# Second gate-row load in two parts at chunks 64 and 71, masks at chunk 52, early halves behind side work

**Trace summary.** How to read it: one execution, slowest core, us unless ns; L and a number is a source line. 1 busy time by engine, 2 the same in 40 slices (tenths; PEclk the granted TensorE clock), 3 DMA queues, 4 the chain that set the end, 5 groups by cost and what they waited for, 6 DMA issues and landing times.

```text
span 573.3 us, 7519 instructions; the slowest of 8 cores (565.9 to 573.3 us)
## 1 busy us (share of the span) xinstructions
PE 489.0 (85%) x3092; PEld 240.8 (42%) x3092; DVE 175.2 (31%) x332; ACT 142.5 (25%) x252; POOL 66.1 (12%) x93
## 2 busy tenths in 40 slices
PE   2999997998999999779999999999957666656757
PEld 2899833863586443245553333333212221122212
DVE  3877835516656750574411200000000000000000
ACT  4837326525832151501012101000000000000001
POOL 1098701000303100322000000000000000000000
PEclk9999999999999999887888888888899999999999
DMA  8999879979837998999979999999999999999995
GB/s 251 309 317 336 277 202 250 342 241 296 292 143 270 317 339 260 345 344 340 293 247 306 344 345 342 348 340 312 342 341 348 344 341 318 340 345 347 345 340 163
DMA packets 28178, 175.71 MB, mean 306 GB/s; under 512 B 3024, under 2 KB 5616, under 8 KB 8560
## 3 DMA queue, kind: packets, MB, share of 16 engines
q1 hardware_dynamic: 27424, 173.44, 90.9%
q10 hardware_dynamic: 720, 1.79, 1.3%
HBM read 174.94 MB, written 0.28 MB: 306 GB/s over the span
## 4 chain that ended last, share of the span: by engine, by line
DMA 50%; PE 36%; DVE 8%; ACT 4%; issue 1%; SPq 0%; ACTq 0%; DVEq 0%
DMA landing<-in_weights 26%; PE main L1280 10%; DMA hi_landing<-in_weights 8%; DMA late_landing<-in_weights 8%; DMA spare_landing<-in_weights 5%; PE main L1273 5%; PE main L1275 5%; PE main L1274 4%; PE side L1298 4%; DMA buf<-gate_rows 3%; DVE gdn_k L1076 2%; DVE ring L910 1%; PE main L1286 1%; PE main L1298 1%; DVE gdn_v L1076 1%
## 5 line engine op out<-in xcount | busy, mean ns | idle before, releaser
L952 DVE TENSOR_TENSOR mix<-q_sq 128x256 f32<-128x256 f32 x16 | 6.8, 425 | 236.0 <-ACT q_sq L830 236.0
L1280 PE MATMUL main<-landing,mix 128*64 128x512 f32 x248 | 69.2, 667 | 10.6 <-DMA landing<-in_weights 9.3
L1280 PE MATMUL side<-landing,h_own 128*64 128x512 f32 x216 | 56.1, 660 | 14.5 <-DMA landing<-in_weights 14.5
L1273 PE MATMUL main<-w_hi,h_hi 128*128 128x512 f32 x128 | 53.1, 415 | 14.9 <-DVE ring L910 10.7
L837 ACT ACTIVATE tok<-side,rstd 128x512 f32<-128x512 f32 x16 | 11.0, 688 | 182.1 <-PE side L1280 182.1
L1275 PE MATMUL main<-w_hi,h_lo 128*128 128x512 f32 x128 | 51.4, 401 | 0.0
L1274 PE MATMUL main<-ring,h_hi 128*128 128x512 f32 x128 | 51.3, 401 | 0.0
L1280 PE MATMUL main<-landing,h_own 128*64 128x512 f32 x200 | 49.7, 601 | 0.0
L910 DVE TENSOR_TENSOR ring<-landing,w_hi 128x1024 fp32r<-128x1024 f32 x32 | 40.1, 1256 | 25.1 <-ACT w_hi L635 24.9
L1280 PE MATMUL side<-late_landing,h_own 128*64 128x512 f32 x120 | 30.4, 642 | 8.8 <-DMA late_landing<-in_weights 8.8
L1280 PEld LDWEIGHTS side<-landing,h_own 128*64 128x64 f32 x216 | 15.7, 148 | 52.1 <-issue 40.4
(11 more groups left out here) (284 smaller groups left out, 593.0 us busy)
## 6 DMA issues: line engine op xcount, KB each, us to landing
landing<-in_weights SPq DMA_DIRECT2D x92, 1024.0 KB, 15.0
late_landing<-in_weights SPq DMA_DIRECT2D x28, 1024.0 KB, 15.2
hi_landing<-in_weights SPq DMA_DIRECT2D x21, 1024.0 KB, 15.3
spare_landing<-in_weights SPq DMA_DIRECT2D x12, 1024.0 KB, 15.2
landing<-in_weights SPq DMA_DIRECT2D x14, 512.0 KB, 11.1
landing<-in_w_kv SPq DMA_DIRECT2D x8, 272.0 KB, 5.3
buf<-in_x_t SPq DMA_DIRECT2D x4, 512.0 KB, 10.9
buf<-gate_rows SPq DMA_DIRECT2D x2, 512.0 KB, 11.7
```

The source lines that it names most:

```text
L952: dve.tensor_tensor(hid[:, f % 2], relu, relu, ALU.mult).then_inc(hid_ready, 1)
L1273: pe.matmul(o, hi, w_h, start=k == 0, stop=False)
L1280: return pe.matmul(tiles(bank, CT)[rows], left, raw(c)[:, j * CT:(j + 1) * CT], start=first, stop=last)
```

**Starting point.**

| what | value |
|---|---|
| time, median of 3 (lowest to highest) | 572.64 us (572.34 to 575.51) |
| the profiled execution: its time, span of its slowest core (7) | 575.07 us, 573.3 us |
| spans of cores 0 to 7 | 568.2, 565.9, 567.0, 570.2, 569.7, 565.9, 571.9, 573.3 us |
| mean granted TensorE clock, cores 0 to 7 | 0.981, 0.991, 0.987, 0.985, 0.984, 0.976, 0.933, 0.936 |
| busy on core 7: PE, DVE, ACT, POOL | 489.0, 175.2, 142.5, 66.1 us |
| moved by DMA on core 7 | 175.71 MB, mean 306 GB/s |
| second load of the gate rows (2 x 512 KB) | issued at 211.4 and 211.8 us |
| ScalarE's wait for it | 7.69 us, until 229.45 us |
| VectorE L1240 then, 128x256 | starts at 230.92 us, takes 1.95 us |

**Computes.**

```python
beta = jax.nn.sigmoid(beta_logit)
g = -jnp.exp(A_log) * jax.nn.softplus(a_logit + dt_bias)
bc, gc = chunk3(beta), jnp.cumsum(chunk3(g), axis=-1)
diff = gc[..., :, None] - gc[..., None, :]
decay = jnp.where(tril, jnp.exp(jnp.where(tril, diff, 0.0)), 0.0)
k_beta = kc * bc[..., None]
A = jnp.where(strict, einsum('bhncd,bhnsd->bhncs', k_beta, kc) * decay, 0.0)
T = jnp.eye(C) + A
w = triangular_solve(T, k_beta * jnp.exp(gc)[..., None])
u = triangular_solve(T, vc * bc[..., None])
qk = jnp.where(tril, einsum('bhncd,bhnsd->bhncs', qc, kc) * decay, 0.0)
...                                  # scan over chunks with state
x = x + concat(y_A, y_B, y_C) @ W_out
x = x + relu(RMSNorm(x) @ W_up)^2 @ W_down
```

**Modification.** The second recurrence's beta rows are loaded at chunk 64 into two free places (columns of `buf[5]` and `q_sq[0]`), its decay rows at chunk 71; before, both were loaded at chunk 86 into `buf[0]` and `buf[3]`. VectorE's product of beta rows and keys is two instructions for `i = 1`. C_PACK goes from chunk 36 to 52. The halves made at chunks 34, 36, 38, 58, 60 and 62 come behind the side work of their chunk on ScalarE and VectorE, as those of chunks 8 to 31 did.

```diff
--- before.py
+++ after.py
@@ -138,7 +138,7 @@
     SMALL = [l for l in range(1, LEVELS) if 2 ** l <= DVE_BLOCK]
 
     PACKED = [l for l in SMALL if 2 ** (l + 1) <= DVE_BLOCK]
-    C_PACK = 4 * CPB + 4
+    C_PACK = 6 * CPB + 4
     DIAG = 4 + len(PACKED)
 
     EARLY = 4 * CPB
@@ -161,7 +161,10 @@
 
     A_ROWS = A_KV + 8
     ROWS_OUT, ROWS_BACK = 40, 44
-    ROWS_AT = GDN_START[0] + 24
+    ROWS_AT = GDN_START[0] + 9
+    BETA_ROWS_AT = GDN_START[0] + 2
+    BETA_SPLIT = [slice(2 * CT, 4 * CT - 2), slice(4 * CT - 2, 4 * CT)]
+    SPREAD = [32, 80]
     DECAY_AT = [GDN_START[0] + 1, GDN_START[0] + 28]
     DECAYED_AT = [DECAY_AT[0] + 2, GDN_START[1] + 1]
 
@@ -184,6 +187,10 @@
     def gdn_steps(i, c):
 
         return [s for s in range(1, GDN_STEPS) if gdn_at(i, s - 1) == c]
+
+    def ahead_of_side(c):
+
+        return c < CPB or (c >= EARLY and BLOCKS[c // CPB][0] in WHOLE if c < NBLK * CPB else False)
 
     def splits_at(c):
 
@@ -423,6 +430,8 @@
             return t.rearrange("p (b c) -> p b c", c=DVE_BLOCK).unsqueeze(1).to_broadcast(
                 [P, CT, P // DVE_BLOCK, DVE_BLOCK])
 
+        beta_rows = [buf[5][:, 2 * P:2 * NB], q_sq[0][:]]
+
         def part(l):
             return buf[1][:, (l % 2) * NB:(l % 2 + 1) * NB]
 
@@ -595,7 +604,7 @@
                 h4 = slice(4 * i, 4 * i + 4)
                 units = 2 * CT
                 rows = tiles(buf[0][:], units)
-                pool.wait_ge(gate_spread, 32 * (i + 1))
+                pool.wait_ge(gate_spread, SPREAD[i])
 
                 pool.wait_ge(gdn_eg, i + 1)
                 pool.tensor_tensor(rows, rows, over(upper_add[:], units), ALU.add).then_inc(gdn_rm, 1)
@@ -699,16 +708,20 @@
                     act.wait_ge(gate_dve, 14)
                     act.activation(kdecay[:], kdiff[:], ACT.Exp).then_inc(gate_act, 1)
 
+                if c == BETA_ROWS_AT:
+
+                    act.wait_ge(gdn_sum, 2)
+                    for t, units in zip(beta_rows, (BETA_SPLIT[0], BETA_SPLIT[1])):
+                        rows = rows_dram[1, units].rearrange("u t -> (u t)")
+                        act.dma_start(t, rows.partition_broadcast(P)).then_inc(gate_spread, 16)
                 if c == ROWS_AT:
 
                     act.wait_ge(gdn_QKT, 1)
-                    act.wait_ge(gdn_MT, 2)
-                    for w, t in enumerate((buf[0], buf[3])):
-                        rows = rows_dram[w, 2 * CT:4 * CT].rearrange("u t -> (u t)")
-                        act.dma_start(t[:], rows.partition_broadcast(P)).then_inc(gate_spread, 16)
+                    rows = rows_dram[0, 2 * CT:4 * CT].rearrange("u t -> (u t)")
+                    act.dma_start(buf[0][:], rows.partition_broadcast(P)).then_inc(gate_spread, 16)
                 for i in range(2):
                     if c == DECAY_AT[i]:
-                        act.wait_ge(gate_spread, 32 * (i + 1))
+                        act.wait_ge(gate_spread, SPREAD[i])
                         if i:
 
                             act.wait_ge(gdn_v1ps, i)
@@ -880,7 +893,7 @@
             for c in range(CHUNKS):
                 if c < CPB - AHEAD:
                     piece(c + AHEAD)
-                if c < CPB or c >= EARLY:
+                if ahead_of_side(c):
                     for o in splits_at(c):
                         hi_of(o)
                 if CPB // 2 <= c < CPB // 2 + NCB:
@@ -891,7 +904,7 @@
                     act.wait_ge(rstd_ln, 1)
                     act.activation(rstd[:], rstd[:], ACT.Exp, scale=-0.5).then_inc(rstd_ready, 1)
                 side_work(c)
-                if CPB <= c < EARLY:
+                if not ahead_of_side(c):
                     for o in splits_at(c):
                         hi_of(o)
             for n in range(NHB):
@@ -1152,10 +1165,18 @@
                     dve.wait_ge(gdn_rs, 2 * i + 2)
                     dve.tensor_tensor(flat(q_t[:]), flat(q_t[:]), half[1][:, 0:OW], ALU.mult).then_inc(gdn_qn, 1)
                 if s == 4:
-                    dve.wait_ge(gate_spread, 32 * (i + 1))
+                    dve.wait_ge(gate_spread, SPREAD[i])
                     dve.wait_ge(gdn_kn, i + 1)
                     dve.wait_ge(gdn_qn, i + 1)
-                    dve.tensor_tensor(buf[3][:], buf[3][:], flat(k_t[:]), ALU.mult).then_inc(gdn_kb, 1)
+                    if i == 0:
+                        dve.tensor_tensor(buf[3][:], buf[3][:], flat(k_t[:]), ALU.mult).then_inc(gdn_kb, 1)
+                    else:
+
+                        dve.wait_ge(gdn_MT, 2)
+                        n = 6 * P
+                        dve.tensor_tensor(buf[3][:, 0:n], beta_rows[0], flat(k_t[:])[:, 0:n], ALU.mult)
+                        dve.tensor_tensor(buf[3][:, n:2 * NB], beta_rows[1], flat(k_t[:])[:, n:2 * NB],
+                                          ALU.mult).then_inc(gdn_kb, 1)
                 if s == 5:
                     dve.wait_ge(gdn_vT, i + 1)
                     dve.tensor_tensor(tiles(buf[6], units), tiles(side_ps(0), units), along(flat(beta[:, h4]), P),
```

**After the run.** The edit hardly moved the run time (-0.35%).

Over 20 executions the changed kernel takes 570.78 us against 573.76 us before; the ratio is 0.9965, 95% interval 0.9952 to 0.9978, which is 2.0 us of 573.8. The times are medians of all executions and the ratio is of the fast ones alone, without those in which the cores of one die were slowed; so it isn't the quotient of the two times. With both kernels on a second chip it was 572.05 against 574.48 us, ratio 0.9961 (0.9947 to 0.9975).

The account below looks back on a forecast made before the run. TensorE's order of chunks was taken to set the pace on the slowest core, the weight stream following; 3.7 - 2.6 + 1.3 - 0.1 = 2.3 us, plus a little for a warm clock, took 572.6 to 569.9 us, range 565.5 to 573.5.

Parts of the forecast that it names:

- three terms on TensorE's path: Masks leaving chunk 36 (3.7 us off), masks coming back at chunk 52 (2.6 us on), gate rows moved earlier (about 1.3 us off).
- The wait of 4.28 us ahead of chunk 40 falls by 3.7 us.: Block 3's third convolution step, freed of masks and side work, ends near 94.7 us; TensorE's wait at chunk 40 loses 3.7 us.
- a little for a clock that stays warm: Ahead of chunk 40 TensorE's clock stays warm; an unsized little on top of the 2.3 us sum.
- At chunk 52 the masks cost 2.6 us in full.: Masks again stand ahead of a third convolution step, at 132.41 us, with TensorE's awaited copy behind; 2.6 us come back.
- strongest way to slower: Idle closed at chunk 40 brings TensorE's lower clock before 237 us, for another 30 us of work; about 576 us, slower chance 0.11.
- At chunk 96, 1.3 us go.: On core 7 earlier gate rows shorten the ScalarE and VectorE chain to the copy TensorE awaits 3.37 us; about 1.3 us go.
- The split of the beta product: Splitting VectorE's beta product costs a fixed part of one instruction, about 0.1 us.
- 1 MB of gate rows: Rows move from a full DMA stretch to one with free time; worth about 3 us to stream-bound cores, not in the sum.

**Why the forecast held, and which of its steps did not.**

The forecast was 569.9 us, 565.5 to 573.5, a gain of 2.3 us from three terms on TensorE's path. The kernel took 570.78 us, 2.0 us or 0.35% less than before. That the sum fits is luck, as its parts do not: up to 282 us TensorE on cores 0 to 3 gained nothing, and the gain is the stream's. "The stream" is the weights on their way through the DMA engines.

**The main cause.** The gate rows left a stretch in which the DMA engines had hardly any time to spare. With that part alone, cores 0 to 3 of a chip whose other four ran at a lower clock took 4.8 us less (564.2 against 569.0 us). With the masks and the changed order alone these four took 1.2 us more, and the whole kernel 0.8% more. That the rows' gain is stream time is read from the profiles and not from a run that separates it: from 215 to 235 us every core moved 281 to 290 GB/s before and 338 to 351 in the changed kernel, which by 550 us has moved 0.73 MB more, 2.1 us of stream, while TensorE is 0.4 us later near 282 us (cores 0 to 3).

**"The wait of 4.28 us ahead of chunk 40 falls by 3.7 us."** The mechanism is right, the size is not: it fell by 2.6, from 4.29 to 1.66 us. The forecast had the step end near 94.7 us. In the changed kernel VectorE first waits 1.03 us for ScalarE's half, which now comes behind an activation, and then takes 2.14 us for its own half, while GpSimd squares the keys; the three steps end at 95.8 us. Core 1:

```profile
92.00 2.14 DVE L923 TENSOR_TENSOR ring<-landing,w_hi 128x1024 fp32r<-128x1024 f32 x1 [1.03 <-ACT w_hi L644]
94.06 1.74 DVE L1089 SCALAR_TENSOR_TENSOR gdn_q<-main,cols_sb,gdn_q 128x64 f32<-128x64 f32 x8
```

A second gain stood in the forecast as "a little for a clock that stays warm": with the wait short the granted clock stays at 1.00 from 84 to 126 us (0.92 to 0.96 before), and TensorE needs 1.6 us less from the start of chunk 40 to chunk 56, once the waits on that way are taken out.

**"At chunk 52 the masks cost 2.6 us in full."** Right: one wait of 1.48 us became 1.71 and 2.19 us, 2.4 us more. With the masks at chunk 46, where VectorE has nothing to do, TensorE is 2.6 us earlier by chunk 56 than in the changed kernel, and cores 0 to 3 end 7.1 us below before. So the masks were moved from one place on the path to another, with a free one between them.

**What the sum left out, twice.** First, the clock: the two waits near chunk 56 lie 1.1 us apart, and with them there six of eight cores were granted 0.87 of the clock from 126 to 165 us, where it was 1.00 before; on these cores TensorE is 2.7 us later by step 22 of the first recurrence (near 208 us) than on the two at 0.96. On core 2 the clock was low twice, behind the two waits and again behind the one at chunk 64:

```profile
137.00:143.00 6.00, 5.73 (x30) 2.55 (x32) 1.96 (x3) 4.34 (x6) 0.00 (x0) 0.50 0.82 304
157.00:160.00 3.00, 3.00 (x9) 2.33 (x8) 3.00 (x3) 2.97 (x3) 1.84 (x1) 0.50 0.12 42
```

Its matmuls last 0.63 us there in place of 0.40 us; that is the lower of the clock's two levels, 1.2 GHz, and a mean of 0.87 is a mixture of both. The Trainium skill, "TensorE: Matmul & The Clock Gate", section "What's actually happening", says that the throttled clock is the default and that activity releases it. By that rule waits can cost more than their length, and the trace agrees: 0.87 on core 2 and 0.96 on core 1, both 1.00 before. The forecast's sum had the clock on the gaining side only. Its strongest way to slower did name a low clock before 237 us, but as a result of the idle time closed at chunk 40, and for 30 us; what came followed new waits and lasted for these 9 us of core 2.

Second, the order: I had given it no cost, and it has one. The halves of chunks 58, 60 and 62 come later on ScalarE, and the copy for which TensorE waits at chunk 64 starts 1 us later (1.95 in place of 0.99 us). With the order alone changed, cores 0 to 3 took 1.6 us more. Alone it also gains nothing ahead of chunk 40.

**"At chunk 96, 1.3 us go."** It was 1.1: from 3.19 to 2.07 us. The wait that went was ScalarE's for the rows. VectorE's normalization still took 1.95 us for 128x256 elements, as it still meets GpSimd's work, but both now come 5 us earlier and off the path. Core 1, GpSimd and VectorE after:

```profile
225.26 1.90 POOL L613 TENSOR_TENSOR buf<-buf,gcum 128x1024 f32<-128x1024 f32 x1
...
225.48 1.95 DVE L1261 SCALAR_TENSOR_TENSOR gdn_q<-gdn_q,cols_sb,buf 128x256 f32<-128x256 f32 x1 [10.38 <-ACT buf L650]
227.47 0.43 DVE L1129 TENSOR_TENSOR mix<-mix,gdn_q 128x256 f32<-128x256 f32 x1
```

The second VectorE instruction, of the same size and with GpSimd idle, takes 0.43 us; before, GpSimd was busy until 234.3 us and it took 2.00 us:

```profile
232.36 1.96 POOL L604 TENSOR_TENSOR buf<-buf,gcum 128x1024 f32<-128x1024 f32 x1
232.60 2.00 DVE L1116 TENSOR_TENSOR mix<-mix,gdn_q 128x256 f32<-128x256 f32 x1
```

The Trainium skill, "SBUF — State Buffer", section "SBUF: two separate sides", says that VectorE, with two operands in SBUF, and GpSimd take a shared pair of ports in turn, each for a whole instruction. By that, VectorE's first instruction would do its 0.43 us of work once GpSimd's ends at 227.16 us, until 227.6; it ended at 227.43, so the trace agrees. The split of the beta product, put at 0.1 us, cost that: 1.30 us for both parts where the one took 1.22.

**The step that failed** is what was said of 1 MB of gate rows: worth 3 us to cores bound by the stream, and left out of the sum, because core 7, the slowest of the profile, was bound by TensorE. That core had a clock of 0.81 from 240 to 400 us in that one execution; cores 6 and 7 had such a low one in 3 of the 20 executions of the changed kernel, and in its profile no core's mean is below 0.979. The term that I set aside is, by these readings, the result, and the three that I added up came to -0.4 us at 282 us instead of 2.3. The set-aside term was too small as well: over the eight cores the 1 MB took 16 to 22% of the DMA engines' time from 205 to 235 us, 4.8 to 6.5 us in place of 3.

**What stays open.** The gain of the row part is not split between stream time and ScalarE's wait. A further 512 KB row load at the old place cost 0.4 us (plus or minus 0.5), where 1.5 us were expected if the gain is stream time and under 0.5 us if it is the shorter chain over ScalarE. That would speak for the chain; but in the changed kernel the stream has free time from 250 to 315 us, where it waits for TensorE, and it had caught up by then. A load put back into the kernel with the masks at chunk 46 was not tried. The changed kernel shows 2.3 us where the parts sum to 3.6 (4.8 less 1.2). DMA time may have been freed that TensorE could not use, or it may be the chip: the parts were measured on one where all cores were granted 0.85 to 0.88 of the clock from 300 to 385 us, the changed kernel on another with 1.00, and it was never run on the first.

**What to carry to other kernels.**

Before side work is moved off the path, look at what stands behind it at the new place: masks of 2.7 us were put ahead of the same kind of step as before, and six chunks earlier they were free. A small load belongs where DMA waits for slots, even if nobody waits for the load itself. And a sum made on the slowest core of one profile holds only if what makes it the slowest, here a clock of 0.81, is there in most executions; here it was in 3 of 20.

**What the runs showed of the hardware.**

The broadcast row loads cost more stream time than their bytes. From 215 to 235 us core 1 moved 5.74 MB before and 6.85 MB after, 1.11 MB less, although DMA counts as 0.92 to 0.99 busy; at the 340 GB/s around it that is 3.3 us on top of the 3 us of the load's own 1 MB, and about 1 us of the 3.3 is time in which DMA was free. The load's own row says the same (core 1, before, 205 to 235 us: packets, MB, share of the 16 engines); 18.4% of 30 us is 5.5 us:

```profile
q10 hardware_dynamic: 288, 1.05, 18.4%
```

With one such load of 512 KB put back into the changed kernel, core 1 moved 308 GB/s from 215 to 235 us where it moved 343 without it, on the same chip. The other load of the same kind, issued near 81 us, shows it as well (core 1, before):

```profile
84.00:92.00 8.00, 8.00 (x70) 2.97 (x68) 2.37 (x7) 6.05 (x10) 0.54 (x1) 1.00 0.98 188
92.00:100.00 8.00, 3.71 (x15) 1.89 (x12) 5.29 (x19) 3.17 (x6) 1.36 (x1) 0.88 1.01 329
```

A share of 0.98 stands beside 188 GB/s and one of 1.01 beside 329. So the busy share alone doesn't tell that a stream runs at its full rate; the GB/s beside it do.
